# Attention on TensorE: transposes and the product with v of an older query tile issued ahead of the new tile's scores

**Trace summary.** How to read it: one execution, slowest core, us unless ns; L and a number is a source line. 1 busy time by engine, 2 the same in 40 slices (tenths; PEclk the granted TensorE clock), 3 DMA queues, 4 the chain that set the end, 5 groups by cost and what they waited for, 6 DMA issues and landing times.

```text
span 2711.7 us, 40182 instructions
## 1 busy us (share of the span) xinstructions
PE 2491.8 (92%) x12868; PEld 2086.1 (77%) x12868; DVE 1928.7 (71%) x2767; ACT 1653.3 (61%) x2798; POOL 706.9 (26%) x690
## 2 busy tenths in 40 slices
PE   6999999997687888888799969999999999998998
PEld 5887887886576677777688858888888888876886
DVE  3475756656566889889424479999999999995452
ACT  4657657465221678778322238888888888884441
POOL 0243343434222556556100021000000000002332
PEclk9999999998899999999899969999999999998999
DMA  5578786866898615600543264446564666114442
GB/s 183 191 201 258 225 243 220 226 217 208 253 303 248 121 25 105 121 13 9 185 148 144 89 233 143 159 147 247 178 225 149 245 240 248 62 39 156 148 137 88
DMA packets 206776, 459.61 MB, mean 169 GB/s; under 512 B 15792, under 2 KB 76336, under 8 KB 202288
## 3 DMA queue, kind: packets, MB, share of 16 engines
q1 hardware_dynamic: 139088, 291.05, 31.7%
q0 software_dynamic: 67552, 166.82, 20.6%
HBM read 328.25 MB, written 129.57 MB: 169 GB/s over the span
## 4 chain that ended last, share of the span: by engine, by line
PE 48%; issue 1%; DVE 1%; DMA 1%; POOL 0%; ACT 0%; SPq 0%; DVEq 0%; POOLq 0%
PE out_psM L1917 7%; PE moe_psG L2303 3%; PE moe_psG L2305 3%; PE moe_psG L2304 3%; PE moe_psU L2305 3%; PE moe_psU L2303 3%; PE moe_psU L2304 3%; PE moe_psY L2305 3%; PE moe_psY L2304 3%; PE moe_psY L2303 3%; PE ple_psG L2656 2%; PE ple_psG L2658 2%; PE ple_psG L2657 2%; PE moe_psT L2297 1%; PE out_psL L1936 1%
## 5 line engine op out<-in xcount | busy, mean ns | idle before, releaser
L2223 DVE TENSOR_TENSOR moe_wl<-moe_w,keep_wh 128x1024 fp32r<-128x1024 f32 x564 | 656.6, 1222 | 46.4 <-ACT keep_wh L2149 46.0
L2149 ACT ACTIVATE keep_wh<-moe_w 128x1024 fp32r (+1 forms) x564 | 565.5, 1053 | 61.5 <-PE moe_psU L2305 34.7
L1260 POOL TENSOR_SCALAR att_pr<-att_pr,att_coef 128x512 f32<-128x512 f32 (+3 forms) x160 | 236.2, 1488 | 156.9 <-DVE att_coef L1373 114.5
L837 PE MATMUL in_psM<-in_whi,in_hhi 128*128 128x512 f32 x640 | 257.6, 402 | 8.1 <-DVE in_wlo L678 6.1
L837 PE MATMUL in_psM<-in_whi,in_hlo 128*128 128x512 f32 x640 | 252.7, 395 | 0.0
L837 PE MATMUL in_psM<-in_wlo,in_hhi 128*128 128x512 f32 x640 | 252.5, 394 | 0.0
L678 DVE TENSOR_TENSOR in_wlo<-in_wraw,in_whi 128x2048 fp32r<-128x2048 f32 (+1 forms) x64 | 146.6, 2291 | 126.9 <-ACT in_whi L544 126.9
L1284 ACT ACTIVATE att_pr<-att_psS,att_nm 128x512 f32<-128x512 f32 (+3 forms) x320 | 196.4, 620 | 47.3 <-DVE att_nm L1350 44.4
L1350 DVE TENSOR_REDUCE att_nm<-att_psS 128x2 f32<-128x1024 f32 (+3 forms) x160 | 169.8, 1062 | 48.3 <-PE att_psS L1451 29.6
L1448 PE MATMUL att_psS<-att_khi,att_qs 128*128 128x512 f32 (+3 forms) x320 | 141.2, 442 | 40.4 <-ACT att_pr L1284 36.8
L2120 POOL DMA_INDIRECT moe_x<-xn_rows,keep_xidx x47 | 49.5, 1054 | 484.1 <-PE moe_psT L2297 473.0
(11 more groups left out here) (328 smaller groups left out, 6175.6 us busy)
## 6 DMA issues: line engine op xcount, KB each, us to landing
in_wraw<-w_in SPq DMA_DIRECT2D x48, 1024.0 KB, 7.0
moe_w<-w_gate SPq DMA_DIRECT2D x16, 2048.0 KB, 10.5
moe_w<-w_up SPq DMA_DIRECT2D x16, 2048.0 KB, 15.4
moe_w<-w_down SPq DMA_DIRECT2D x16, 2048.0 KB, 21.1
decayed<-in_o POOLq DMA_DIRECT2D x16, 1796.0 KB, 9.0
rec_qk<-decayed SPq DMA_DIRECT2D x16, 1796.0 KB, 10.9
y_rows<-moe_y POOLq DMA_DIRECT2D x47, 512.0 KB, 4.3
tok<-in_st POOLq DMA_DIRECT2D x48, 256.0 KB, 4.5
```

Source lines behind the costliest of these rows:

```text
L837: last = pe.matmul(out_, l, r, start=(k == 0 and i == 0), stop=(k == KD - 1 and i == 2))
L1260: pool.tensor_scalar(pr1[:, G % 3, cut], pr1[:, G % 3, cut], coef[:, G % 2, 1, j:j + 1], None, ALU.mult).then_inc(scaled, 1)
L2149: act.activation(wh[:, ring(t, n)], raw(n, slot), ACT.Copy).then_inc(wh_ok, 1)
L2223: dve.tensor_tensor(wl[:, ring(t, n)], raw(n, slot), wh[:, ring(t, n)].bitcast(F32), ALU.subtract).then_inc(wl_ok, 1)
```

**Old kernel.**

| what | value |
|---|---|
| median of three runs | 2711.02 us |
| the profiled execution: time, span | 2713.74 us, 2711.7 us |
| attention's score products start | 891.1 us to 1284.0 us |
| TensorE matmul busy, whole span | 2491.8 us (92%) |
| VectorE busy, whole span | 1928.7 us (71%) |
| ScalarE busy, whole span | 1653.3 us (61%) |
| GpSimd busy, whole span | 706.9 us (26%) |

**Reference program.**

```python
def attend_block(args):
    qb, blk = args
    scores = jnp.einsum("bqhcd,bkhcd->bhcqk", qb, k)        # c: two score maps
    q_pos = blk * Q_BLOCK + jnp.arange(Q_BLOCK)
    mask = key_pos[None, :] <= q_pos[:, None]
    probs = jax.nn.softmax(jnp.where(mask, scores, MASK_VALUE), axis=-1)
    weights = probs[:, :, 0] - lam * probs[:, :, 1]
    return jnp.einsum("bhqk,bkhv->bqhv", weights, v)
```

**Change tried.** In every step j of a tile, TensorE's list has the scores of the new tile's chunk j last instead of first. The lists of the other engines, the buffers and all semaphore waits stay as they are, and so does the number of instructions.

```diff
             for G in range(T + 3):
                 for j in range(4):
-                    if j < chunks(G):
-                        scores(G, j)
                     if j < chunks(G - 3):
                         turn_weights(G - 3, j)
                     if 1 <= j and j - 1 < chunks(G - 3):
                         times_values(G - 3, j - 1)
+                    if j < chunks(G):
+                        scores(G, j)
                 if chunks(G - 3) == 4:
                     times_values(G - 3, 3)
```

**Outcome.** New time over old: 1.0272, so slower.

The changed kernel took 2788.63 us, the median of four runs (2784.2 to 2794.59), beside 2713.3 us for the kernel before, now the median of four runs too: a ratio of 1.0272, 95% interval 1.0258 to 1.0286. It is slower by 75 us, above the range that was given.

A forecast was written before the change was run, and what follows sets the result against it. The prediction took a loop through the two score buffers, with no engine full, to bound the attention's long tiles. 48 x 1.5 = 72 us, less some 29 us, left +43 us: 2754 us, range 2726 to 2784 us.

The forecast's parts named there:

- the main mechanism: Attention's long tiles: the product with v waits for ScalarE's copy behind the exponentials, so scores start some 1.5 us later.
- the sum of the loops: Attention: about 96 chunks with a product ahead, half met by each of two interleaved loops: 48 x 1.5 = 72 us.
- slack: Tiles' edges, short tiles and narrow last chunks: idle time set against the 72 us, within the estimated 29 us taken off.
- a tile's first transpose: At a tile's first chunk only a transpose goes ahead of the scores; no cost was counted for it.
- The loop's length: Long attention tiles, loop through the two score buffers: from 4.0 to about 5.5 us for two chunks.
- The raw sum: Attention: 48 x 1.5 = 72 us of added time, before anything is taken off.
- The deduction: Attention: some 29 us, an estimate, off the 72 us for slack and ScalarE's earlier transposes, leaving +43 us.
- the other half of the deduction: Attention: part of the 29.9 us in which ScalarE waits for transposes comes back, as they now come earlier.

The follow-up runs named there:

- the slowest kernel of the study: Only the products with v put ahead of the scores, transposes left behind them, against the kernel before: 2852.7 us, ratio 1.0504.

**Why the prediction was wrong.**

The forecast was 43 us slower (2754 us, range 2726 to 2784 us), and 75 us were measured (2713.3 to 2788.63 us). The direction and the main mechanism were right. What failed is the step from the sum of the loops, 72 us, down to 43 us: too much was taken off for slack, and a tile's first transpose, put at nothing, cost 13 to 17 us.

**Direction and mechanism: right.** The forecast was slower, because the product with v of old chunk j-1 would come between the end of the exponentials of new chunk j-2 and the scores of chunk j, and would have to wait there for ScalarE's copy, which stands behind those exponentials. This is the main cause of the measured 75 us. It is shown by moving the copies of ScalarE alone: with TensorE's changed list kept and the copies one chunk earlier, which takes the late copy from 48 of the 96 such products, the kernel took 2750.59 us, 38 us less. The same edit with TensorE's old list made it 38 us slower (2751.13 us beside 2713.17), so the gain is not the edit's own. With the early copies, and TensorE's list changed only for the 48 products whose copy is early and for the transposes behind a tile's first, the kernel took 2725.63 us, a ratio of 1.0037 to the kernel before: a product ahead of the scores costs little where it doesn't wait for its copy.

The Trainium skill states on "TensorE: Matmul & The Clock Gate", under "Step-by-step: what each phase is for", that matmuls stay in program order and only weight loads are pulled ahead. On the order of the matmuls the trace of the changed kernel agrees: the scores at 1198.59 came behind the product at 1197.68, which had waited 0.41 us for the copy, though the exponentials that these scores had to wait for had ended at 1196.79.

**The loop's length: right.** The loop through the two score buffers was put at 5.5 us for two chunks in place of 4.0. In the changed kernel the exponentials of three chunks in a row started at 1198.49, 1201.06 and 1203.86 us: 5.37 us. The mean over the twelve tiles of four chunks behind one of three is the same, 5.37 us for the first two steps; in the four tiles behind one of four it is 5.80 us.

**The raw sum: near, in part by luck.** 48 turns of 1.5 us, 72 us, stand beside 75 measured. But the sum held one mechanism and the measurement holds two. With each tile's first scores put back ahead of its first transpose, which leaves the 96 products ahead, the kernel took 2772.06 us beside 2718.79, 53 us more (56 us by the ratio of 1.0208).

**The deduction: this step failed.** 29 us were taken off for slack at the tiles' edges and in short tiles, and for part of the 29.9 us in which ScalarE waited for transposes; that led to 2754 us, with 2784 as the upper end. By the 53 to 56 us just named, 16 to 19 of the 29 us were there, an estimate that takes the other transposes to be free; so this term was 10 to 13 us too large. The rest is a term that the forecast put at nothing, with the words that at a tile's first chunk only a transpose goes ahead. The edges brought a new wait. A tile's first transposes, now ahead of its first scores, wait for VectorE's combine of that chunk, which VectorE does only behind the maxima and coefficients of the tile between. The changed kernel at such a place (start us, us, engine, instruction, idle before it and its releaser):

```profile
1036.85 0.95 DVE L1350 TENSOR_REDUCE att_nm<-att_psS 128x2 f32<-128x768 f32 x1
...
1037.72 1.00 DVE L1385 SCALAR_TENSOR_TENSOR att_pr<-att_pr,att_coef 128x512 f32<-128x512 f32 x2
...
1038.51 0.66 PE L1460 MATMUL att_psW<-att_ident,att_pr 128*128 128x128 f32 x4 [1.88 <-DVE att_pr L1385]
...
1038.92 0.47 PE L1448 MATMUL att_psS<-att_khi,att_qs 128*128 128x512 f32 x1
```

TensorE stood 1.88 us for the combine, and the scores behind it with it. There are 31 such waits, 37.7 us. Putting the first scores of each tile back in front brought the waits down to 3.6 us and the kernel to those 2772.06 us, some 17 us of the loss; with the transposes alone ahead the kernel took 13 us more than before (2731.58 us beside 2718.79). So the size of the second part is 13 to 17 us, and it was missing from the sum.

Of the other half of the deduction, earlier transposes, next to nothing came. ScalarE's wait for transposes fell by 13 us over the attention (35.7 to 22.7), while ScalarE waited longer for the maxima (44.4 to 131.8 us). With the transposes alone ahead it fell by 20 us (to 15.7), and the tiles of three and four chunks became some 3.5 us shorter in all. A wait that ends earlier on an engine whose next instruction is held by the loop is hardly a gain.

**What the parts don't tell.** They don't add: transposes alone ahead of the scores cost 13 us, products alone ahead 134 us, both together 75 us. With the products ahead and the transposes behind the scores, product, scores, transposes and copy close a ring in every chunk (3.20 us); putting the transposes ahead as well opens it. On top of the earlier copies (38 us back), putting each tile's first scores ahead of its first transpose again, and its first old product, whose copy stays late, behind scores again, gave another 27 us (ratio 1.0137 to 1.0037); how these divide between the two was not isolated, and of the 10 us left with 48 products ahead no cause was shown.

**What to carry to other kernels.**

When one in-order list is rearranged, write down for every moved instruction what it waits for and where its releaser stands in the other engine's list; if the releaser stands behind the very work that the next instruction in line was waiting for, the move puts both in series. Price the new loop by rows of the timeline, and take slack off only where a row shows that idle time stays idle in the new order: here 29 us were taken off without such a row, 16 to 19 us of them held, and the tiles' edges took 13 to 17 us more. The two lists have to be moved together: the same copy, one chunk earlier, gained 38 us with one order of TensorE and lost 38 us with the other.

**What was not expected of the hardware.**

Nothing of the chip itself was unexpected. With TensorE idle more often in the attention its granted clock hardly moved: the mean over the span was 0.967 in the changed kernel, 0.97 before, and 0.965 in the slowest kernel of the study (2852.7 us).
